# Attention inputs in two feature halves: modulation columns, then query rows, then the other half

## The edit

- The modulation weights are loaded in two halves of the feature chunks (chunks 0 to 3 of shift and scale, then 4 to 7), each in eight loads over the contraction; the query weights are loaded as eight row chunks, four behind each half. The context is loaded behind the second half of the modulation weights.
- The turned tokens stay in PSUM, and modulation reads them there and writes `hT`; the copies to SBUF are gone. Latent tokens are turned, normalised and modulated apart from context tokens.
- The queries are accumulated chunk by chunk of the contraction: eight groups of 128x256 stand open in four PSUM banks (two to a bank, each bank zeroed by a matmul first), and each chunk adds to all eight.
- High parts of the tokens and of the first four weight steps are made ahead of the taking of the queries; the low parts of the tokens are made two steps of the `w_ada` sum earlier. The sums over partitions (`ada_sum`) come after steps 2, 5, 9, 13 and no longer after 0, 3, 6, 10. The key and value blocks wait for the modulation products of their half, and the first of them waits for no step of the sum any more.
- The host orders the columns of one bias of 2,048 numbers otherwise.

```diff
-        ada_slot = [warena[:, k * UNIT:(k + 1) * UNIT] for k in range(KC)]
+        ada_slot = [[warena[:, (KC * h + k) * D:(KC * h + k + 1) * D].rearrange("p (s n) -> p s n", s=2)
+                     for k in range(KC)] for h in range(2)]
         q_words = KC * BANK
-        qkv_at = [dn0, dn0 + q_words] + [b * q_words for b in range(4)]
-        qkv_blk = [warena[:, a:a + q_words].rearrange("p (k n) -> p k n", k=KC) for a in qkv_at]
+        wq_sb = warena[:, dn0:dn0 + 2 * q_words].rearrange("p (k n) -> p k n", k=KC)
+        kv_at = [b * q_words for b in range(4)]
+        kv_blk = [warena[:, a:a + q_words].rearrange("p (k n) -> p k n", k=KC) for a in kv_at]
...
+        def shift_at(k, v):
+
+            return ada[:, k // 4 * KC + k % 4, v:v + 1]
+
+        def turned_at(v, k):
+
+            bank = ((2, 3), (0, 1))[k // 4][k % 2] if v == 0 else ((0, 1), (4, 5))[k // 4][k % 2]
+            at = k // 2 % 2 * SEQ
+            return psum[:, bank, at:at + SEQ]
+
+        def q_at(n):
+
+            return psum[:, (6, 7, 2, 3)[n // 2], n % 2 * SEQ:(n % 2 + 1) * SEQ]
...
-        SUM_AFTER = (0, 3, 6, 10)
+        SUM_AFTER = (2, 5, 9, 13)
 
         SPLITS_AT = {(0, 4): range(4), (1, 2): (4,), (1, 5): (5,), (2, 0): (6,), (2, 2): (7,), (2, 4): (8,),
-                     (2, 6): (9,), (3, 3): (10,), (3, 6): (11,)}
+                     (2, 6): (9,), (3, 1): (10,), (3, 3): (11,), (3, 5): (12,), (3, 7): (13,)}
...
-            sp.dma_start(ctx_sb[:], ctx[0].rearrange("(t p) n -> p t n", p=P)).then_inc(ctx_in, 16)
-            for k in range(KC):
-                sp.dma_start(ada_slot[k], w_ada[0, k * P:(k + 1) * P, 0:2 * D]).then_inc(ada_in[k], 16)
+            w_ada0 = w_ada[0, :, 0:2 * D].rearrange("(k p) (s n) -> p k s n", p=P, s=2)
+            wq = w_qkv[0].rearrange("(k p) n -> p k n", p=P)
+            for h in range(2):
+                for k in range(KC):
+                    sp.dma_start(ada_slot[h][k], w_ada0[:, k, :, h * BANK:(h + 1) * BANK]).then_inc(ada_in[h][k], 16)
+                if h == 1:
+                    sp.dma_start(ctx_sb[:], ctx[0].rearrange("(t p) n -> p t n", p=P)).then_inc(ctx_in, 16)
+                for k in range(4 * h, 4 * h + 4):
+                    sp.dma_start(wq_sb[:, k, :], wq[:, k, 0:D]).then_inc(wq_in[k], 16)
...
-            for b in range(6):
-                if b >= 2:
-
-                    sp.wait_ge(ada_used, 2 * (b - 1))
-
-                    sp.wait_ge(ada_step, (2, 6, 14, 23)[b - 2])
-                sp.dma_start(qkv_blk[b], wq[:, :, b * BANK:(b + 1) * BANK]).then_inc(qkv_in[b], 16)
+            for b in range(4):
+
+                sp.wait_ge(ada_used, KC * (1 + b // 2))
+                if b >= 1:
+
+                    sp.wait_ge(ada_step, (6, 14, 23)[b - 1])
+                sp.dma_start(kv_blk[b], wq[:, :, D + b * BANK:D + (b + 1) * BANK]).then_inc(kv_in[b], 16)
...
-                    pool.wait_ge(ada_used, KC - 1)
...
-            def turn_tokens(k):
+            def turn_tokens(v, k):
 
                 if k == 0:
-                    pe.wait_ge(xn_ready, TA)
-                if k >= 4:
-
-                    pe.wait_ge(xT_dve if k % 2 == 0 else xT_act, k // 2 - 1)
-                for t in range(TA):
-                    mm = pe.transpose(psum[:, k % 4, t * P:(t + 1) * P], xn[:, t, k * P:(k + 1) * P], ident[:])
+                    pe.wait_ge(xn_ready, TT * (v + 1))
+                if v == 1 and k == 0:
+
+                    pe.wait_ge(hT_dve, KC // 2)
+                    pe.wait_ge(hT_act, KC // 2)
+                for t in range(TT):
+                    mm = pe.transpose(turned_at(v, k)[:, t * P:(t + 1) * P], xn[:, TT * v + t, k * P:(k + 1) * P],
+                                      ident[:])
                 mm.then_inc(xT_ps, 1)
 
-
-
+            def ada_part(h, k):
+
+                pe.wait_ge(ada_in[h][k], 16)
+                for b in range(4):
+                    mm = pe.matmul(psum[32 * b:32 * (b + 1), 4, h * SEQ:(h + 1) * SEQ], silu[:, k, :],
+                                   ada_slot[h][k][:, b // 2, b % 2 * SEQ:(b % 2 + 1) * SEQ],
+                                   start=(k == 0), stop=(k == KC - 1))
+                mm.then_inc(ada_used, 1)
+
+            def turn_ada(h):
+
+                pe.wait_ge(ada_rows_sb, h + 1)
+                for c in range(2):
+                    at = h * SEQ + c * P
+                    mm = pe.transpose(psum[:, 5, at:at + P], ada_rows[:, at:at + P], ident[:])
+                mm.then_inc(adaT_ps, 1)
+
+            def zero_bank(b):
+
+                pe.matmul(psum[:, b, :], nothing, every[:].unsqueeze(1).to_broadcast([P, 4, P]), start=True, stop=True)
+
+            def q_part(k, groups):
+
+                for n in groups:
+                    if n == 0:
+
+                        pe.wait_ge(hT_dve if k % 2 == 0 else hT_act, k // 2 + 1)
+                        pe.wait_ge(wq_in[k], 16)
+                    mm = pe.matmul(q_at(n), wq_sb[:, k, n * P:(n + 1) * P], hT[:, k, 0:SEQ],
+                                   start=False, stop=(k == KC - 1), skip_group_check=True)
+                    if k == KC - 1:
+                        mm.then_inc(proj_ps, 1)
+                    elif n == 7:
+                        mm.then_inc(q_used, 1)
+
+            zero_bank(6)
+            zero_bank(7)
             for k in range(KC):
-                pe.wait_ge(ada_in[k], 16)
-                for b in range(4):
-                    mm = pe.matmul(psum[32 * b:32 * (b + 1), 4, :], silu[:, k, :],
-                                   ada_slot[k][:, b * BANK:(b + 1) * BANK], start=(k == 0), stop=(k == KC - 1))
-                mm.then_inc(ada_used, 1)
-                if 1 <= k < KC - 1:
-                    turn_tokens(k - 1)
-            turn_tokens(KC - 2)
-
-            pe.wait_ge(ada_rows_sb, 1)
-            for c in range(4):
-                mm = pe.transpose(psum[:, 5, c * P:(c + 1) * P], ada_rows[:, c * P:(c + 1) * P], ident[:])
-            mm.then_inc(adaT_ps, 1)
-            turn_tokens(KC - 1)
+                ada_part(0, k)
+                if k == 4:
+                    turn_tokens(0, 0)
+                    turn_tokens(0, 1)
+                if k == 5:
+                    turn_tokens(0, 2)
+                    turn_tokens(0, 3)
+                if k == 6:
+                    turn_tokens(0, 4)
+                    turn_tokens(0, 5)
+            turn_ada(0)
+            turn_tokens(0, 6)
+            turn_tokens(0, 7)
+
+            q_part(0, range(4))
+
+            pe.wait_ge(hT_dve, 2)
+            pe.wait_ge(hT_act, 2)
+            zero_bank(2)
+            zero_bank(3)
+            q_part(0, range(4, 8))
+            q_part(1, range(8))
+            for k in range(4):
+                ada_part(1, k)
+            q_part(2, range(8))
+            for k in range(4, KC):
+                ada_part(1, k)
+            q_part(3, range(4))
+            turn_ada(1)
+            q_part(3, range(4, 8))
+            q_part(4, range(8))
+            for k in range(4):
+                turn_tokens(1, k)
+            q_part(5, range(8))
+            for k in range(4, KC):
+                turn_tokens(1, k)
+            q_part(6, range(8))
+            q_part(7, range(8))
...
-            for n in range(8):
-                blk, j = n // 4, n % 4
-                if j == 0:
-                    pe.wait_ge(qkv_in[blk], 16)
-                if n >= 4:
-                    pe.wait_ge(proj_sb, n - 3)
-                for k in range(KC):
-                    if n == 0:
-
-                        pe.wait_ge(hT_dve if k % 2 == 0 else hT_act, k // 2 + 1)
-                    mm = pe.matmul(psum[:, j, 0:SEQ], qkv_blk[blk][:, k, j * P:(j + 1) * P], hT[:, k, 0:SEQ],
-                                   start=(k == 0), stop=(k == KC - 1))
-                mm.then_inc(proj_ps, 1)
...
-                        if k == 0:
+                        if k == 0 and blk == 0:
+
+                            pe.wait_ge(proj_sb, (4, 4, 6, 8)[j])
...
-                if s == STEPS - 3:
+                if s == STEPS - 2:
...
-            deviation(1, 0, TA)
-
+            def modulate(v, k):
+
+                act.wait_ge(xT_ps, KC * v + k // 4 * 4 + 4)
+                act.activation(hT[:, k, v * SEQ:(v + 1) * SEQ], turned_at(v, k), ACT.Identity,
+                               bias=shift_at(k, v), scale=a1[:, k, v:v + 1]).then_inc(hT_act, 1)
+
+            token_squares(0)
+            token_squares(1)
+            deviation(1, 0, TT)
+            for h in range(2):
+                if h == 1:
+                    token_squares(2)
+                    token_squares(3)
+                act.wait_ge(a1_ready, 2 * (h + 1))
+                for k in range(4 * h + 1, 4 * h + 4, 2):
+                    modulate(0, k)
+            deviation(2, TT, TA)
             for k in range(1, KC, 2):
-                act.wait_ge(xT_ps, k + 1)
-                act.copy(hT[:, k, :], psum[:, k % 4, :]).then_inc(xT_act, 1)
-            act.wait_ge(xT_act, KC // 2)
```

(169 more changed lines are left out.)

## The program it belongs to

```python
sh1, sc1, g1, sh2, sc2, g2 = jnp.split((silu_c @ w_ada[i] + b_ada[i])[:, None, :], 6, axis=-1)
csh1, csc1, cg1, csh2, csc2, cg2 = jnp.split(silu_cc @ w_ada[i] + b_ada[i], 6)
hc = modulate(rms_norm(ctx, norm_g[i, 0]), csh1, csc1)      # h * (1 + scale) + shift
h = modulate(rms_norm(x, norm_g[i, 0]), sh1, sc1)
w = w_qkv[j]
q, k, v = [split_heads(t) for t in jnp.split(h @ w, 3, axis=-1)]
kc, vc = [split_heads(t) for t in jnp.split(hc @ w[:, D_MODEL:], 2, axis=-1)]
y = neighbourhood_attention(q, k, v, kc, vc, rpb[j]) @ w_o[j]
x = x + g1 * rms_norm(y, norm_g[i, 1])
x = x + g2 * rms_norm(moe(modulate(rms_norm(x, norm_g[i, 2]), sh2, sc2), *moe_w), norm_g[i, 3])
```

## The kernel as it stood

| | us |
|---|---|
| median of 3 runs | 1249.24 (1246.81 to 1251.29) |
| the profiled execution, its own time | 1247.92 |
| its span in the profile | 1246.1 |
| TensorE busy | 1013.1 (81%) |
| VectorE busy | 274.2 (22%) |
| ScalarE busy | 258.3 (21%) |

### One profiled run, no edit

How to read it: one execution, slowest core, us unless ns; L and a number is a source line. 1 busy time by engine, 2 the same in 40 slices (tenths; PEclk the granted TensorE clock), 3 DMA queues, 4 the chain that set the end, 5 groups by cost and what they waited for, 6 DMA issues and landing times.

```text
span 1246.1 us, 23833 instructions
## 1 busy us (share of the span) xinstructions
PE 1013.1 (81%) x9137; PEld 435.1 (35%) x9138; DVE 274.2 (22%) x690; ACT 258.3 (21%) x492; POOL 67.8 (5%) x96
## 2 busy tenths in 40 slices
PE   5789999979976789799977686696979789776665
PEld 1677765443321234234321231132324223311111
DVE  1287536252111011112201010010111101100002
ACT  2322336222211122122211111121212112211111
POOL 1112024620000000000000000000000000000000
PEclk9899999979987799899977888798989979977877
DMA  9959834779999983799999999999999999999995
GB/s 366 360 193 352 199 146 150 274 276 400 422 420 421 421 344 130 309 403 420 421 421 420 420 419 422 421 421 420 422 419 421 421 421 393 420 421 422 420 421 209
DMA packets 73662, 454.79 MB, mean 365 GB/s; under 512 B 8772, under 2 KB 10820, under 8 KB 23304
## 3 DMA queue, kind: packets, MB, share of 16 engines
q1 hardware_dynamic: 68408, 435.11, 85.7%
q0 software_dynamic: 5168, 18.48, 4.1%
HBM read 452.51 MB, written 1.05 MB: 364 GB/s over the span
## 4 chain that ended last, share of the span: by engine, by line
DMA 32%; PE 32%; SPq 22%; issue 6%; DVE 6%; ACT 1%; POOL 0%; DVEq 0%; ACTq 0%
SPq L286 20%; PE psum L766 13%; DMA warena<-in_w_down 9%; DMA parena<-in_w_down 7%; DMA work<-in_w_down 7%; PE psum L798 6%; DMA warena<-in_w_qkv 5%; PE psum L619 2%; PE psum L602 2%; DMA warena<-in_w_gu 2%; DMA parena<-in_w_gu 2%; PE psum L531 2%; DMA work<-in_w_ada 2%; PE psum L709 1%; PE psum L577 1%
## 5 line engine op out<-in xcount | busy, mean ns | idle before, releaser
L766 PE MATMUL psum<-warena,work 128*32 128x512 f32 x1776 | 264.1, 715 | 52.0 <-DMA warena<-in_w_gu 51.4
L1306 DVE TENSOR_SCALAR work<-psum 128x256 f32<-128x256 f32 x47 | 20.0, 425 | 673.0 <-PE psum L766 673.0
L766 PE MATMUL psum<-parena,work 128*32 128x512 f32 x984 | 137.7, 671 | 27.5 <-DMA parena<-in_w_gu 27.2
L766 PEld LDWEIGHTS psum<-warena,work 128*32 128x32 f32 x1776 | 53.7, 120 | 231.7 <-DMA warena<-in_w_gu 141.4
L996 ACT ACTIVATE work<-work 128x256 f32<-128x256 f32 x47 | 19.6, 416 | 516.7 <-DVE work L1306 516.7
L798 PE MATMUL psum<-warena,work 128*32 128x256 f32 x1600 | 99.6, 381 | 17.7 <-DMA warena<-in_w_down 17.7
L766 PEld LDWEIGHTS psum<-parena,work 128*32 128x32 f32 x984 | 28.2, 114 | 121.6 <-DMA parena<-in_w_gu 73.9
L798 PE MATMUL psum<-parena,work 128*32 128x256 f32 x1008 | 63.6, 385 | 6.0 <-DMA parena<-in_w_down 6.0
L798 PEld LDWEIGHTS psum<-warena,work 128*32 128x32 f32 x1600 | 48.3, 110 | 55.8 <-DMA warena<-in_w_down 24.4
L996 ACT ACT_TABLE_LOAD x47 | 60.3, 1283 | 1.3 <-issue 0.5
L723 PE MATMUL psum<-work 32*128 32x256 f32 x768 | 59.9, 429 | 0.6 <-ACT work L1005 0.6
(11 more groups left out here) (210 smaller groups left out, 1050.8 us busy)
## 6 DMA issues: line engine op xcount, KB each, us to landing
warena<-in_w_gu SPq DMA_DIRECT2D x144, 1024.0 KB, 26.5
parena<-in_w_gu SPq DMA_DIRECT2D x89, 1024.0 KB, 26.1
warena<-in_w_down SPq DMA_DIRECT2D x76, 1024.0 KB, 26.0
parena<-in_w_down SPq DMA_DIRECT2D x39, 1024.0 KB, 26.7
work<-in_w_gu SPq DMA_DIRECT2D x23, 1024.0 KB, 27.0
work<-in_w_down SPq DMA_DIRECT2D x13, 1024.0 KB, 26.8
warena<-in_w_qkv SPq DMA_DIRECT2D x6, 2048.0 KB, 18.4
warena<-in_w_ada SPq DMA_DIRECT2D x8, 1024.0 KB, 15.8
```

Of the source, the lines that this page charges most:

```text
L766: mm = pe.matmul(gate_up[part_rows(q)], xgT[:, k % PC, k // PC, :], gate_and_up(unit[k], q), start=False, stop=(k == KC - 1))
```

## On the chip

The kernel needs nearly the same time, 0.42% more.

| | before | changed |
|---|---|---|
| median of 12 runs, us | 1248.28 (1246.23 to 1252.69) | 1253.32 (1251.71 to 1256.04) |
| profiled execution, its own time | 1247.92 | 1251.99 |
| its span in the profile | 1246.1 | 1250.2 |

The changed kernel is slower: ratio 1.0042, 95% interval 1.0031 to 1.0052, that is 3.9 to 6.5 us.

What follows compares the result with a forecast made beforehand. The prediction took TensorE, behind a load, as the bound where the change acts. Queries ending 13 to 14 us earlier, counted as 13 less 2.5 for the second key block, gave about 10.5 us: 1238.5 us, range 1230 to 1246.

Steps and rivals of the forecast that it cites:

- the attention's gain: Ahead of the experts: queries end 13 to 14 us earlier, first key step 12 to 14 us earlier, about 10.5 us net.
- 2.5 of 13 us: Key and value steps: they catch up with the second key block's load and lose 2 to 3 us.
- keep the end of the ring off the chain: Key and value stretch: the later sums over partitions were to stop the ring's end from delaying the chain; no separate size.
- the ring: Ring of modulation weights, feeding the `w_ada` sum; its end was forecast to stay off the chain.
- the second key block: Issued after the sum's sixth step, behind the low parts, needing 13.8 us to land; the key steps lose 2 to 3 us.
- the 13 to 14 of the forecast: End of the queries: TensorE's some 41 us of work, done as data arrive, ends at about 49 us, 13 to 14 earlier.
- The way on, high parts on ScalarE and low parts on VectorE: New chain before the first key step: ScalarE about 5 us for tokens, 4 for weights, then VectorE; step at 58 to 60.
- all behind shifts along: After the key and value steps: everything behind, expert weights above all, shifts with the gain of about 10.5 us.
- a way to be slower by 5 us: Interleaved waits, key steps no earlier than 72 us, late ring, lower clock: 1254 us; chance of slower 0.05.
- a late ring: Part of the slower case: the ring starts later and delays the third and fourth key and value blocks; no separate size.

## Looking back

### Why the prediction was wrong

**The main cause.** The forecast was 10.5 us faster; the change made the kernel 0.42% slower, 5.0 us between the medians. The traces split it: the first expert block, forecast about 10.5 us earlier, begins 0.5 us later, so the attention's whole gain was eaten, and another 3.5 us are lost in the experts, of whose work the change touches nothing. What ate the gain is told below: sums that the change had moved later, and with these put back a load that the earlier start runs into.

The 3.5 us, most of what makes the kernel slower and not merely equal, come from where the expert loop lies in TensorE's program: the change made the program ahead of it 144 instructions longer. At each of the three jumps back of the loop TensorE waits 6.6 to 7.5 us in either kernel; in the changed one it runs four gate matmuls and stops again, so that at the first of these jumps, ahead of the thirteenth block, the fifth gate matmul comes 2.7 us late, and the lower clock level that follows costs 1.0 us more. With 112 further instructions at the start of TensorE's program, 256 in all, the second waits vanished, the experts took 938.4 us and the ratio fell from 1.0042 to 1.0015. The kernel before with 144 idle instructions, and no other edit, got the second waits (2.3, 1.7 and 1.8 us), experts of 941.7 us and a ratio of 1.0050. The traces tie the waits to the supply of instructions: a DMA queue named for instructions moves a packet of 16 KB within the first wait and another about the time of the second, and in the kernels with second waits TensorE came back 1.3 to 1.5 us after the end of that packet, all twelve times. The Trainium skill, page Runtime: NRT & Kernel Launch, section Instruction fetch mechanics, says that instructions are refilled in blocks of 256 and that a taken branch to a page that isn't at hand forces a fetch. The runs agree: a shift by 144 brings the second wait, one by 256 doesn't; no other shift was run.

**The step that failed first: the attention's gain.** The prediction gave back 2.5 of 13 us between the first key step and the end of the values. All was given back: the steps began 10.3 us earlier (61.9 and not 72.2 us), and the last of them started at 174.4 us, 1.1 us later than before. It judged that the later sums over partitions (`ada_sum`, a TensorE product that adds up each quarter of the sum over `w_ada`) "keep the end of the ring off the chain". The reverse is true: VectorE works in order, and after each quarter of the sum it waits for TensorE's total before it goes on with the ring and the low parts of the weights. TensorE now comes to that product only two or three steps later, so VectorE stood 9.5, 11.0 and 5.2 us where it had stood 2.1 each time, the ring stood with it, and TensorE then waited 9.3 us for low parts. Moved late in the kernel before, with nothing else changed, the same sums cost 8.2 us of the attention and a ratio of 1.0073.

**Does that alone explain the lost gain?** No. With the sums early again, the changed kernel's first expert block came at 281.5 us in one trace, the fastest of ten executions, and that is 4.1 us ahead of the kernel before and not 10. With the padding too it came at 286.0 us. The second key block is issued only when the ring has done its sixth step, and it was there at 81.5 and 86.8 us in these two traces, against 85.2 in the kernel before, though the key steps began 9 to 11 us earlier. VectorE stood behind it, and TensorE waited 5.9 and 10.4 us for VectorE's quarters of the sum, against 2.4 before. This is the term of the prediction that was sized too small: it had 2 to 3 us for the second key block. The medians show no gain from the early sums in the changed kernel (ratio 1.0038 against 1.0042, and padded 1.0012 against 1.0015). So the earlier start runs into the late sums, and without them into that load. In the two traces the load took 13.8 and 17.1 us; why it lands later in some executions wasn't isolated.

**What was right.** The query matmuls did move under the loads: TensorE was busy 18.8 us of 20 to 40 us, not 10.6. They ended 12.7 us earlier, near the 13 to 14 of the forecast, but by luck: the prediction put their end at 49 us and not at 62.7, having read the chain's row of 96 matmuls (23.5 us) as all of them. All 128 took 30.4 us and ended at 69.6 us; in the changed kernel they end at 56.9. The two errors, of 7 and 8 us, cancel. The way on, high parts on ScalarE and low parts on VectorE, was named; it ended at 61.9 us and not at 58 to 60, and TensorE idled 5.0 us ahead of the key steps.

**The other step that failed: all behind shifts along.** The prediction let the experts start and end by the same shift. TensorE's program was taken to cost nothing by its length ahead of a loop, and that cost 3.5 us. With its loop back in place, the changed kernel stood at 1.0015 (1.0001 to 1.0030), so some slowing may be left that the traces don't place.

The prediction also named a way to be slower by 5 us, at 1254 us. It hit the size by luck, with other reasons: key steps at 72 us or later, and a late ring. Of these only the held-up ring came, by the sums.

### What to carry to other kernels

Before an instruction on one engine is moved later, ask who waits for it in order, and what stands behind that wait; here a product of 1.7 us held up the engine that feeds every later step. An earlier start is worth what the next supply can follow: look for the load or the low part that comes last once the old bound is gone. Moving the product between two engines may only move the wait: with the sums late VectorE waited for TensorE, with the sums early TensorE waited for VectorE. And when a stage that wasn't edited gets longer in every execution, look at the waits put down to issue behind each jump back and at the packets of the instruction queue beside them, and pad the program to other lengths before blaming the edit; here 144 and 256 instructions told the two apart.

### What the runs showed of the hardware

The place of a loop in TensorE's program can cost time. Here, with weight loads of some 420 GB/s beside it, there was at each of three jumps back a wait of 6.6 to 8.2 us in every kernel, and a second one of 1.4 to 2.3 us when the program ahead was 144 instructions longer, but not when it was 256 longer. Packets of 16 KB on the instruction queue lie beside both waits, and TensorE comes back from the second 1.3 to 1.5 us after a packet's end. At the thirteenth block the second stop put the fifth gate matmul back by 2.7 us, though the wait in the trace is 1.6 us, and the granted clock added 1.0 us: it was 0.50 in 510 to 515 us and 0.86 in 515 to 520, against 0.80 and 1.00 without the second wait. Only the first of the three second waits stayed in the time of the kernel: block 34 came 7.7 us late, but block 37 came 3.9 us late, as block 33 had ahead of the last jump.
